# Recurrence units one step further apart with three projection buffers, and the narrowing of the convolved input on ScalarE from unit 14 on

### What does this kernel compute?

```python
h = rmsnorm(x, g_mix); p = h @ w_in                       # lru_x, lru_gate, sc_b, sc_c, sc_v, gate_lru, gate_sc
xc = causal_dwconv(lru_x, lru_conv_w) + lru_conv_b        # 4 taps
r = sigmoid(xc @ w_a + b_a); i = sigmoid(xc @ w_x + b_x)  # block diagonal
log_a = -8 * softplus(-lam) * r; a = exp(log_a)
u = sqrt(-expm1(2 * log_a)) * (i * xc)
h_t = a_t * h_{t-1} + u_t                                 # recurrence over positions
y_lru = (gelu(lru_gate) * h) @ lru_w_out
y_sc = (sc_b * causal_dwconv(sc_c * sc_v, sc_conv_w)) @ sc_w_out
x = x + (sigmoid(gate_lru) * y_lru + sigmoid(gate_sc) * y_sc) @ w_o
h = rmsnorm(x, g_ffn); u = causal_dwconv(h @ ffn_w_up, ffn_conv_w)
x = x + (silu(u_gate) * u_val) @ ffn_w_down
return rmsnorm(x, g_final)
```

### Which lines change?

The unit loop is rearranged. The projection runs three units ahead instead of two, with three buffers ab; rr becomes a single buffer and the scan writes into ii. On DVE the scan of unit i-1 comes after the narrowing of unit i, the three taps of the next unit are spread over the unit, and the narrowing comes after the second product. On ACT the two exponentials come ahead of the second tanh (up to unit 23), and xc_start is for unit i+2. From unit 14 on the narrowing is an ACT copy at the end of the unit instead of a DVE copy. Four of the eight weight halves (32 tensor_scalar operations) move from ACT to DVE. The row of inverse norms is spread by a matmul with a broadcast column against the identity, without the diagonal that DVE used to build. In units 22 and 23 gx goes to banks 6 and 7. The two weight slots that are free first are used in another order. scan and keep_state hold the lines that stood at the end of the DVE unit, with ii in place of rr as the scan's output.

```diff
     for w in (1, 2):
-        plan[8 * w - 2][1].append(("rs", w, 0))
-        plan[8 * w - 2][2].append(("rs", w, 1))
+        plan[8 * w - 3][2].append(("rs", w, 0))
+        plan[8 * w - 2][0].insert(0, ("rs", w, 1))
...
+def gate_bank(i, which):
+    return 6 if which == 1 and i in (22, 23) else 4
+
+
+NARROW_ACT = 14
...
+def lx_units(i):
+
+    return [2, 3] if i == 0 else [i + 3] if i + 3 < NU else []
...
-SLOT = [j % 2 if j < 12 else (j - 12) % NSLOT for j in range(len(SLABS))]
+SLOT = [j % 2 if j < 12 else (0, 2, 1, 3, 4, 5)[(j - 12) % NSLOT] for j in range(len(SLABS))]
...
-        ab = [at("ab%d" % i, [128, 1027], F32, R_D + 4128 * i) for i in range(2)]
-        xc = [at("xc%d" % i, [128, 1024], F32, R_D + 8256 + 4096 * i) for i in range(2)]
-        rr = [at("rr%d" % i, [128, 1024], F32, R_D + 16448 + 4096 * i) for i in range(2)]
-        ii = [at("ii%d" % i, [128, 1024], F32, R_D + 24640 + 4096 * i) for i in range(2)]
-        xcb = at("xcb", [128, 1024], BF16, R_D + 32832)
+        ab = [at("ab%d" % i, [128, 1027], F32, R_D + 4128 * i) for i in range(3)]
+        xc = [at("xc%d" % i, [128, 1024], F32, R_D + 12384 + 4096 * i) for i in range(2)]
+        rr = at("rr", [128, 1024], F32, R_D + 20576)
+        ii = [at("ii%d" % i, [128, 1024], F32, R_D + 24672 + 4096 * i) for i in range(2)]
+        xcb = at("xcb", [128, 1024], BF16, R_D + O_DG)
...
+        def narrowed(eng, i):
+            if i < NARROW_ACT:
+                eng.wait_ge(xcb_done, i + 1)
+            else:
+                eng.wait_ge(xcb_act, i - NARROW_ACT + 1)
...
                 if p[0] == "rs":
-                    pe.wait_ge(wdg_done, 8 * (p[1] - 1) + 4 * p[2] + 4)
-                    pe.matmul(ps[:, bk, :], lhsT=onesf[:, :], rhs=wdg[:, :, :], start=True, stop=True).then_inc(result, 1)
+                    pe.wait_ge(wrs_done, p[1])
+                    pe.wait_ge(identf_in, 16)
+                    for b in range(4):
+                        s0 = 88 + 4 * p[2] + b
+                        last = pe.matmul(ps[:, bk, 128 * b:128 * (b + 1)], lhsT=sm[:, s0:s0 + 1].to_broadcast([128, 128]),
+                                         rhs=identf[:, :], start=True, stop=True)
+                    last.then_inc(result, 1)
...
-                pe.wait_ge(xcb_done, i + 1)
+                narrowed(pe, i)
...
-                pe.wait_ge(tanh_done, 2 * i + 1)
+                if gate_bank(i, 1) == 4:
+                    pe.wait_ge(tanh_done, 2 * i + 1)
+                else:
+                    pe.wait_ge(z_done, 24)
+                    pe.wait_ge(tanh_done, 2 * i)
                 gate_matmul(i, 1)
                 for p in PLAN[i][1]:
                     piece(p)
-                if i + 2 < NU:
-                    lx_project(i + 2)
+                for u in lx_units(i):
+                    lx_project(u)
...
-                act.wait_ge(scan_done, i - 1)
-                act.activation(out=v2(ab[i % 2][:, 3:1027]), in_=ps[:, lx_bank(i):lx_bank(i) + 2, :], func=AF.Copy).then_inc(lx_copied, 1)
+                act.wait_ge(scan_done, i - 2)
+                act.activation(out=v2(ab[i % 3][:, 3:1027]), in_=ps[:, lx_bank(i):lx_bank(i) + 2, :], func=AF.Copy).then_inc(lx_copied, 1)
...
             def gate_tanh(i, which):
                 act.wait_ge(result, RESULT_NO[(("ga", "gx")[which], i)])
-                if i >= 2:
-                    act.wait_ge(scan_done, i - 1)
-                    act.wait_ge(state_done, min(i - 1, NPRE))
-                    if i - 2 >= 16:
-                        act.wait_ge(hh_done, min(i - 17, 8))
-                dst = (rr, ii)[which][i % 2]
+                if which == 0:
+                    if i >= 1:
+                        act.wait_ge(u_done, i)
+                    dst = rr
+                else:
+                    if i >= 2:
+                        act.wait_ge(scan_done, i - 1)
+                        act.wait_ge(state_done, min(i - 1, NPRE))
+                        if i - 2 >= 16:
+                            act.wait_ge(hh_done, min(i - 17, 8))
+                    dst = ii[i % 2]
...
+            xc_start(0)
             scale_weights(2)
             scale_weights(3)
-            xc_start(0)
-            tile_squares(9)
+
+            def narrow(i):
+                act.wait_ge(tap_done, 3 * i + 3)
+                act.wait_ge(result, RESULT_NO[("gx", i - 1)])
+                act.activation(out=xcb[:, :], in_=xc[i % 2][:, :], func=AF.Copy).then_inc(xcb_act, 1)
+
+            def decay(i):
+                c = i % 8
+                act.wait_ge(tanh_done, 2 * i + 1)
+                act.wait_ge(tap_done, 3 * i + 3)
+                if i < NPRE:
+                    act.wait_ge(lh_out, i + 1)
+                act.activation(out=ab[i % 3][:, 0:1024], in_=rr[:, :], func=AF.Exp, scale=sm[:, 8 + c:9 + c],
+                               bias=sm[:, 8 + c:9 + c]).then_inc(a_done, 1)
+                act.activation(out=rr[:, :], in_=rr[:, :], func=AF.Exp, scale=sm[:, c:c + 1],
+                               bias=sm[:, c:c + 1]).then_inc(a2_done, 1)
+
             for i in range(NU):
-                q, c = i % 2, i % 8
                 gate_tanh(i, 0)
-                if i >= 1:
+                if i == 0:
+                    xc_start(1)
+                else:
                     for p in PLAN[i - 1][2]:
                         read_piece(p)
                 if acc_place(i, 0) is not None:
                     sc_acc(acc_place(i, 0))
-                if i + 1 < NU:
-                    xc_start(i + 1)
-                gate_tanh(i, 1)
+                if i < NPRE:
+                    decay(i)
                 for p in PLAN[i][0]:
                     read_piece(p)
+                gate_tanh(i, 1)
                 if acc_place(i, 1) is not None:
                     sc_acc(acc_place(i, 1))
-                act.wait_ge(tanh_done, 2 * i + 1)
-                act.wait_ge(tap_done, 3 * i + 3)
-                if i < NPRE:
-                    act.wait_ge(lh_out, i + 1)
-                act.activation(out=ab[q][:, 0:1024], in_=rr[q][:, :], func=AF.Exp, scale=sm[:, 8 + c:9 + c],
-                               bias=sm[:, 8 + c:9 + c]).then_inc(a_done, 1)
-                act.activation(out=rr[q][:, :], in_=rr[q][:, :], func=AF.Exp, scale=sm[:, c:c + 1],
-                               bias=sm[:, c:c + 1]).then_inc(a2_done, 1)
+                if i >= NPRE:
+                    decay(i)
+                if i == 0:
+                    tile_squares(9)
+                if i in (5, 13):
+                    tile_squares(10 + i)
                 act.wait_ge(a2_done, i + 1)
-                act.activation(out=rr[q][:, :], in_=rr[q][:, :], func=AF.Sqrt, scale=-1.0,
+                act.activation(out=rr[:, :], in_=rr[:, :], func=AF.Sqrt, scale=-1.0,
                                bias=1.0).then_inc(root_done, 1)
+                if i in (5, 13):
+                    window_rms((i + 3) // 8)
                 if acc_place(i, 2) is not None:
                     sc_acc(acc_place(i, 2))
+                if 1 <= i < NU - 2:
+                    xc_start(i + 2)
                 for p in PLAN[i][1]:
                     read_piece(p)
                 if i + 1 < NPRE:
 
                     act.activation(out=sm[:, 121:122], in_=sm[:, 72:73], func=AF.Tanh)
-                if i < 14:
+                if i < 13 and i != 5:
                     tile_squares(10 + i)
-                if i in (5, 13):
-                    window_rms((i + 3) // 8)
-                if i < 4:
-                    scale_weights(4 + i)
+                if i == 0:
+                    xc_start(2)
+                if NARROW_ACT <= i + 1 < NU:
+                    narrow(i + 1)
 
...
+            def halo_out(i):
                 dve.wait_ge(lx_scaled, i + 1)
                 dve.wait_ge(lh_in, i + 1)
-                dve.tensor_copy(out=lh[:, c, :], in_=ab[q][:, 1024:1027]).then_inc(lh_out, 1)
-
-            def conv(i):
-                c, q = i % 8, i % 2
-                if i >= NPRE:
-                    dve.wait_ge(lh_out, i - 7)
-                    dve.tensor_copy(out=ab[q][:, 0:3], in_=lh[:, c, :]).then_inc(lh_in, 1)
+                dve.tensor_copy(out=lh[:, i % 8, :], in_=ab[i % 3][:, 1024:1027]).then_inc(lh_out, 1)
...
+            def conv_tap(i, s):
+                c, q, tap = i % 8, i % 2, 2 - s
+                if s:
+                    dve.wait_ge(tap_done, 3 * i + s)
+                else:
+                    dve.wait_ge(xc_init, i + 1)
...
+            def scale_weights(h):
+
+                dve.wait_ge(wst_in[h % 2], 16 * (h // 2 + 1))
+                for k in range(8):
+                    kk = 8 * (h % 2) + k
+                    dve.tensor_scalar(out=wlx[:, h // 2, kk, :], in0=wst[h % 2][:, k, :], scalar1=colp(P_G1 + kk),
+                                      scalar2=None, op0=ALU.mult).then_inc(w_scaled_v, 1)
...
             for i in range(NU):
-                q, k, c = i % 2, i // 8, i % 8
+                q = i % 2
```

(166 more changed lines are left out.)

21 lines of the change are left out of this document (removed).

### What does the profiler show before the change?

One profiled execution on the slowest core, in us unless ns is written; L12 is line 12 of the kernel. 1 busy time (PEld: TensorE's weight loads), 2 busy tenths in 40 slices (PEclk: granted clock), 3 DMA queues, 4 the chain that ended last, 5 costly groups with the idle time before them and its releaser, 6 DMA issues.

```text
span 2001.3 us, 30574 instructions; the slowest of 8 cores (1994.4 to 2001.3 us)
## 1 busy us (share of the span) xinstructions
PE 1882.6 (94%) x11714; PEld 1148.3 (57%) x11714; DVE 1075.7 (54%) x1207; ACT 768.5 (38%) x879; POOL 112.4 (6%) x192
## 2 busy tenths in 40 slices
PE   0898998998989999999999999999999999999986
PEld 0444454454556666666666656556565565655666
DVE  5768788887762111112465453654536545365447
ACT  5489778667882001101223313122131221312243
POOL 0000000000000000000000000000000000000035
PEclk9898999999999999999999999999999999999998
DMA  9955945227546554456664526445364453644504
GB/s 268 264 157 135 189 118 108 30 32 117 74 66 114 81 79 69 64 77 88 134 123 78 85 48 100 76 72 85 49 99 78 71 85 51 98 78 70 85 1 169
DMA packets 42287, 193.65 MB, mean 97 GB/s; under 512 B 4000, under 2 KB 18592, under 8 KB 22944
## 3 DMA queue, kind: packets, MB, share of 16 engines
q0 software_dynamic: 18432, 132.65, 42.5%
q1 hardware_dynamic: 23712, 59.05, 9.6%
HBM read 315.94 MB, written 8.39 MB: 162 GB/s over the span
## 4 chain that ended last, share of the span: by engine, by line
PE 73%; DVE 10%; ACT 6%; DMA 5%; issue 4%; SPq 0%; DVEq 0%; ACTq 0%; POOL 0%; POOLq 0%
PE ps L628 30%; PE ps L392 17%; PE ps L648 12%; PE ps L581 4%; PE ps L430 3%; PE ps L467 3%; DVE xc L1056 3%; PE ps L675 2%; DMA wox<-w_o 2%; DVE rr L1148 2%; DVE ii L1141 1%; DMA xm<-xmT 1%; DMA xT<-xpT 1%; DMA xf<-xpT 1%; DVE ab L1036 1%
## 5 line engine op out<-in xcount | busy, mean ns | idle before, releaser
L628 PE MATMUL ps<-h2T,slab 128*128 128x342 bf16 x4128 | 600.6, 307 | 0.0
L628 PEld LDWEIGHTS ps<-h2T,slab 128*128 128x128 bf16 x4128 | 399.9, 97 | 200.5 <-issue 2.9
L430 PE MATMUL ps<-hT,slab 128*128 128x342 bf16 (+1 forms) x1456 | 236.0, 318 | 22.0 <-ACT sb_c L769 11.2
L648 PE MATMUL ps<-gated,slab 128*128 128x512 bf16 x1152 | 250.1, 379 | 0.0
L392 PE MATMUL ps<-hT,slab 128*128 128x342 bf16 x1536 | 230.5, 308 | 0.0
L1266 DVE TENSOR_TENSOR xr<-ps,xr 128x1024 f32<-128x1024 f32 x144 | 172.1, 1218 | 98.5 <-PE ps L648 98.2
L1233 DVE SCALAR_TENSOR_TENSOR acv<-upv,par_s,acv 128x1024 f32<-128x1024 f32 x88 | 112.7, 1280 | 196.0 <-ACT acv L940 196.0
L430 PEld LDWEIGHTS ps<-hT,slab 128*128 128x128 bf16 x1456 | 145.6, 101 | 111.7 <-issue 28.3
L392 PEld LDWEIGHTS ps<-hT,slab 128*128 128x128 bf16 x1536 | 149.5, 97 | 75.8
L648 PEld LDWEIGHTS ps<-gated,slab 128*128 128x128 bf16 x1152 | 112.7, 98 | 134.7
L1233 DVE SCALAR_TENSOR_TENSOR acg<-upg,par_s,acg 128x1024 f32<-128x1024 f32 x88 | 112.7, 1281 | 117.1 <-ACT acg L940 117.1
(11 more groups left out here) (134 smaller groups left out, 1853.4 us busy)
## 6 DMA issues: line engine op xcount, KB each, us to landing
slab<-w_up POOLq DMA_DIRECT2D x44, 1024.0 KB, 10.2
slab<-w_inp POOLq DMA_DIRECT2D x36, 1024.0 KB, 11.6
slab<-w_dn POOLq DMA_DIRECT2D x22, 1024.0 KB, 10.7
xt<-xw SPq DMA_DIRECT2D x16, 1024.0 KB, 5.6
xm<-xmT SPq DMA_DIRECT2D x16, 514.0 KB, 14.3
xs<-xmT SPq DMA_DIRECT2D x48, 171.0 KB, 5.6
xf<-xpT SPq DMA_DIRECT2D x16, 512.0 KB, 19.6
wst<-w_lx SPq DMA_DIRECT2D x8, 1024.0 KB, 17.2
```

Of the source, the lines that this page charges most:

```text
L430: last = pe.matmul(ps[:, bk, 0:c1 - c0], lhsT=wv[:, k, w0:w0 + 128], rhs=hT[:, k, c0:c1], start=(k == 0), stop=(k == KC - 1))
L628: last = pe.matmul(ps[:, 3 * wi + g, 0:GW], lhsT=wv[:, k, wi * 128:wi * 128 + 128], rhs=h2T[:, g, k, :], start=(k == 0), stop=(k == KC - 1))
L648: last = pe.matmul(ps[:, d0 + nb, :], lhsT=wd[cl // 2][:, cl % 2, m * 128:(m + 1) * 128], rhs=gated[H % 2][:, cl, nb * 512:(nb + 1) * 512] ...
```

### How fast was the old version?

| what | value |
|---|---|
| time, median of 3 runs | 2000.59 us (1999.82 to 2001.35) |
| profiled execution, its own time | 2002.89 us |
| span of its slowest core | 2001.3 us (all cores: 1994.4 to 2001.3) |
| PE busy | 1882.6 us, 94% |
| DVE / ACT busy | 1075.7 us, 54% / 768.5 us, 38% |
| mean granted TensorE clock, cores | 0.985 to 0.989 |
| chain that ended last | PE 73%, DVE 10%, ACT 6%, DMA 5%, issue 4% |

### Did it help?

Slower: a run takes 0.94% more time than it did.

| what | before | changed |
|---|---|---|
| time, median of 5 runs | 1999.82 us | 2022.89 us |
| ratio changed / before, 95% interval | 1 | 1.0094 [1.0079, 1.0109] |
| profiled execution: its time, span of its slowest core | 2002.89, 2001.3 us | 2012.43, 2010.9 us |
| spans of its cores | 1994.4 to 2001.3 us | 2003.6 to 2010.9 us |
| end of the units: first matmul of the output projections, by the timeline | 597.3 us | 607.8 us |

A forecast was written before the change was run, and what follows sets the result against it. The order of work in the units holds TensorE up, and after about 600 us TensorE itself bounds. Savings of 16 + 6 + 3 = 25 us less 4 us of new waiting: 2000.6 - 21 = 1979.6 us, range 1965 to 1997.

The forecast's parts named there:

- after the units TensorE is the bound: After the recurrence units, from about 600 us: TensorE bounds, so what the units save comes off the end one for one.
- the wait of the second gate matmul for the first tanh: In the units, 150 to 600 us: 17.9 us of TensorE idle behind ScalarE's queue, of which about 16 us should go.
- all smaller gaps: In the units, 150 to 600 us: of the other 17 us of TensorE gaps, 6 us should go.
- TensorE runs slowed after fewer gaps: In the units: TensorE runs slowed after gaps, so fewer gaps should save 3 us.
- the weights cost VectorE about 9 us: In the units: four weight halves leave ScalarE, saving it 13 us, and put perhaps 9 us on VectorE.
- the way to slower that was feared: In the units: VectorE becomes the queue TensorE waits for, 0.25 us per unit, 2008 us; slower had chance 0.09.
- from unit 14 ScalarE has room for the narrowing: From unit 14: 12 us (18 x 0.69) move from VectorE to ScalarE, which had 44 us free from 350 to 500.
- about 4 us of new waiting at the changes of window: At the two changes of window: xT transfers took 20 us to land, units get shorter than that; about 4 us lost.

### Why was the prediction wrong?

The forecast was 1980 us, range 1965 to 1997, with 86% given to faster; the kernel became 0.94% slower. The main cause is that the rearranged order removed 33 us of TensorE's waits between 100 and 620 us and made 43 us of new ones, of which the forecast held only 4. With the narrowing put back on VectorE alone, the median span of a core over all compared executions fell from 2008 to 1997 us; with the late transfers at the two changes of window taken away as well, it was 1979 us, 17 us below the kernel before.

- **Forecast: after the units TensorE is the bound, so what they save or lose reaches the end one for one: right.** The units ended 10.5 us later and the span was 9.6 us longer. With the narrowing on VectorE and both kinds of late transfer left out they ended 16.9 us earlier than before and the span was 18.0 us shorter.
- **Forecast: the wait of the second gate matmul for the first tanh goes almost entirely, 16 us: right, and a little more.** From 100 to 620 us it fell from 20.7 us in 11 waits to 0.7 us in 2. The waits for the banks of the pieces fell from 14.4 to 1.0 us; 6 us had been forecast for all smaller gaps.
- **Forecast: 3 us because TensorE runs slowed after fewer gaps: this failed with the gaps.** The gaps did not shrink: the waits summed to 39.0 us before and 48.6 after. TensorE's busy time is 1882.6 us before and 1883.5 after, its granted clock from 100 to 620 us 0.97 and 0.96.
- **Forecast: the weights cost VectorE about 9 us: right, and the way to slower that was feared, VectorE as the queue that TensorE waits for, did not come.** The 32 operations kept VectorE busy for 8.7 us, TensorE waited 3.0 us for its narrowing, and before the changes of window the units ran at TensorE's pace: unit 5 began 6.0 us earlier than before with 6.9 us more projection done, so 12.9 us had been won by 198.6 us. That this path to slower was priced at 2008 us, near the changed kernel's spans, is luck.
- **Forecast: from unit 14 ScalarE has room for the narrowing, 44 us free from 350 to 500: this step failed.** The room was read from the stretch of units 15 to 24, but the copy also went into units 24 to 31, where ScalarE was already 83.8% busy before the change (500 to 600 us): three table loads of 1.28 us, the Gelu reads and the copy of the projection come there. The narrowing copy was also priced at VectorE's 0.69 us; ScalarE takes 1.05 us. With it ScalarE had 14.1 us of work and 2.1 us of waits for TensorE in a closed loop, so units 25 to 28 went from 14.7 to 16.2 us. By the Trainium skill, page ScalarE: Activation LUTs, section What ACT_TABLE_LOAD costs, a table load takes about 1283 ns; the trace agrees (1.28 us each). The page adds a drain of about 1380 ns to a switch, and this trace does not show it: a load at 565.19 us began 0.02 us after the activation before it had ended, and the next activation began 0.01 us after the load.
- It is the engine and not the place in its queue: with the copy moved up to right behind the root the units still took 15.7 us and the median core span was 2006.5 us, and TensorE waited for the piece banks instead. On VectorE the copy has a place too, behind the second product, yet it is ready 1.7 us early and the units take 14.8 us. That is worth 11 to 12 us.
- **The last units were put at nothing, and this term was missing.** With the projection three units ahead, TensorE has none left in units 29 to 31. In units 29 and 30 it waited 8.2 and 5.8 us for the narrowing on ScalarE, and with the narrowing on VectorE still 5.0 us each. Against the kernel before, and with the extra projection counted, the stretch from unit 24 on lost 17.2 us, and 7.6 us with the narrowing on VectorE. That the longer lead is the cause of these 7.6 us is argued from the waits; no run undid it alone.
- **Forecast: about 4 us of new waiting at the changes of window: the mechanism was right, the size off by a factor of four.** The last projection of a window frees the buffers for the next one. At the first change the first projection of the next window now starts 12.45 us after it instead of 17.9 (before, two halts of the units had stretched this), at the second 14.75 us instead of 15.8. The transfers of the input (xT) still landed 19 and 24 us after their issue at the first change, where the DMA engines were busy to 0.99 (185 to 225 us). The forecast left out that the tile for the norms, loaded at the same time through the same DMA engines, is now summed ahead of the root instead of behind it, so that ScalarE stood 8.5 and 8.4 us, and with it the product, the scan and the reciprocal. Units 5 and 13 took 26.4 and 26.3 us; without both kinds of transfer 13.6 and 16.9. Together this was worth 16 to 18 us (median core span 1997 us without the narrowing on ScalarE, 1979 without the transfers too).
- The gain of the first units was thus gone at unit 14, which started 8.1 us later than before with 6.9 us more projection done. About 8 us were won again by unit 24 (486.8 us, 486.6 before, and one projection less to do), and the last units lost more than that.
- What stays open: how much of the 16 to 18 us is the bandwidth of the DMA engines and how much the order of the loads. No run changed that order.

### What carries over to other kernels?

Price a moved instruction in every stage that it enters, not in the stage where the receiving engine has room, and with the duration on the receiving engine; then close the loop from one release to the next and see if the engine's busy time plus its own waits still fits in the bound engine's time. When an order is tightened, ask for each buffer that is refilled by a transfer how long it has now between its last reader and its next one: a halt in the old schedule may have been what hid the landing. Two waits that end together hide each other, so each must be taken away alone and both together. An engine that runs one step further ahead is also out of that work one step earlier: look at what then covers the others in the last steps.

### What did the runs show of the hardware that was not expected?

Two cores of a pair can run a stretch at a lower clock while the other pair of the same die does not. In the kernel with the narrowing on DVE, cores 4 and 5 spanned 2018.6 and 2020.9 us, cores 6 and 7 1996.7 and 1997.9 us. The view by stretches of core 5 and of core 0 (the eighth figure is the granted clock of PE):
```profile
core 5: us, PE busy (x) PEld busy (x) DVE busy (x) ACT busy (x) POOL busy (x), PEclk, DMA share, GB/s
...
520.00:540.00 20.00, 20.00 (x98) 10.44 (x96) 10.35 (x10) 14.38 (x15) 0.53 (x1) 0.81 0.37 53
```
```profile
core 0: us, PE busy (x) PEld busy (x) DVE busy (x) ACT busy (x) POOL busy (x), PEclk, DMA share, GB/s
...
520.00:540.00 20.00, 20.00 (x111) 10.48 (x109) 13.39 (x13) 18.05 (x18) 1.06 (x2) 1.00 0.42 78
```
At 0.81 a unit of 14.8 us took 17.9 us. The Trainium skill, page TensorE: Matmul & The Clock Gate, section Seeing it yourself, has a peak-current limiter that grants 13/16 of the clock, 0.81, to a whole die; the trace agrees on the level, but here one pair of cores had it and the other pair of its die did not. With the changed kernel a lower clock took one or two cores to between 2020 and 2024 us in 4 of the 7 executions that the ratios compare, while most other cores stayed near those of the profiled execution; that is most of the 7 to 9 us of the measured 19 that the schedule leaves over. In the kernel before, a pair of cores had a mean clock under 0.98 in 2 of 34 such executions. Why it came more often with some kernels, and whether the change itself brings it about, was not settled.
